# A causal 31-tap depthwise convolution shared out anew between TensorE and VectorE

## The chip, the cores and the metric

One core of a Trainium2 chip runs the whole program. The metric is the device time of one execution in microseconds (us). The engines are called as in the profile: PE is the matrix engine (TensorE), DVE is VectorE, ACT is ScalarE, POOL is GpSimd, SP is SyncE, which here issues nearly all DMAs.

## The reference, cut to what matters

Two layers on 256 tokens of 1024 channels, all in float32. Each layer is a token mixer and then a mixture of experts; layer 0's mixer is the Conformer convolution module, and the change is inside it.

```python
def causal_depthwise_conv(x, w, b):        # w: (31, 1024), one filter for each channel
    y = lax.conv_general_dilated(x, w[:, None, :], window_strides=(1,), padding=[(k - 1, 0)], ...)
    return y + b

def conformer_conv(h, w1, b1, dw, dwb, ln_g, ln_b, w2, b2):
    a, g = jnp.split(h @ w1 + b1, 2, axis=-1)
    v = a * jax.nn.sigmoid(g)
    v = causal_depthwise_conv(v, dw, dwb)
    mu, var = mean and variance of v over the channels
    v = silu((v - mu) * rsqrt(var + EPS) * ln_g + ln_b)
    return v @ w2 + b2
```

Around it: x = x + gate(c) * f(RMSNorm(x) * (1 + scale(c)) + shift(c)). The 14 vectors scale, shift and gate ("parts" 0 to 13) are matrix products of a conditioning vector with 4 MB of weights each. Layer 0's mixer uses parts 0 to 2; its experts use parts 3 to 5. After the mixer a router picks two of 32 experts for each token, and the chosen experts' weights (gate, up, down; 2 MB each) are read from HBM.

## The kernel before, in words

Activations lie with channels on the 128 partitions: a chunk is 128 channels x 256 tokens, and there are eight (`DC`). The instruction streams of the engines are written out by hand, each in program order, with semaphores between them.

The convolution stage runs as follows.

- **GLU projections, PE, L1423.** For m = 0 to 7, 16 products fill one PSUM bank (m % 4) with both halves of chunk m. From m = 4 on PE waits until the bank is read.
- **GLU, ACT L636 and DVE L914.** ACT takes the sigmoid of one half; DVE multiplies it into `vconf[:, m]`, a row of 30 zeros and 256 tokens, and raises `v_ready`.
- **Convolution, DVE, L926 and L930.** `DVE_CHUNKS` (0, 1, 3, 5, 6) are computed one tap per instruction: acc = v shifted by k x weight + acc. `conv_order()` makes the list: two chunks alternate, and GLU m is put in when the list is `GLU_EVERY` x m - `GLU_AHEAD` = 18 m - 3 entries long.
- **Convolution, ACT and POOL.** `POOL_CHUNKS` (2, 4): ACT makes each tap's product (L652) into a ring of eight tiles, POOL adds them (L528), 60 adds.
- **Convolution, PE, L1475.** `PE_CHUNK` 7: 31 products with a diagonal matrix of the tap's weights. POOL builds the 31 diagonals early (L521).
- **Layer norm.** PE makes the mean over the channels (L1486) once all chunks are there; DVE subtracts it (L940); ACT squares (L658); PE sums the squares (L1490); ACT takes the root (L660); DVE the reciprocal (L942); DVE and ACT normalise and apply SiLU (L952, L956, L663, L947); PE multiplies with w2 (L1436, L1443).
- **Modulation parts.** For one part PE runs 16 products of 512 columns, four side by side in 32-column groups of the array (`ada_sum`, L1386), ACT copies the rows out (`ada_rows`, L591), PE sums them into columns (`ada_cols`, L1401), ACT copies those (`ada_back`, L595). For part 2 `ada_sum` and `ada_rows` come right after the GLU projections, `ada_cols` and `ada_back` behind PE's convolution chunk. Part 4 is computed on DVE, after the last SiLU (L857, L859). POOL adds the bias of part 2's step to X (`x_bias`, L539).
- **Parameters.** Small vectors are loaded as rows, transposed by PE (`params`, L1368) and copied by DVE (L831). The fifth such transpose, `params(4, 1)`, stands behind the GLU projections.
- **SP's list.** x, parts 0 and 1, w1 in eight pieces (L371), small vectors, router weights, part 2, w2; then, after all GLU projections, parts 3 and 4, the guess of expert phase 1 (`guess(0, 1)`: the weights of experts 0 to 3, loaded before the router has decided), three pieces of phase 3 into `side` (the third only when POOL has finished its adds), then phase 0, part 5 and so on. After the router, SP loads the chosen experts (L408, L413) in six phases for each turn, into a ring of three buffers.

Of the kernel before, what the change touches and what calls it, by code (L numbers as in the profile page):

```python
# [16 lines left out]
ALU = mybir.AluOpType  # L17
# [3 lines left out]
P = 128  # L21
T = 256
# [30 lines left out]
PAR_TILES = [96, 88, 112, DW_ROWS, DW_ROWS]  # L53
# [39 lines left out]
def trunk(nc, x, c, ada_w, ada_b, norm1_g, norm2_g, cm_w1, cm_b1, cm_dw, cm_dwb, cm_ln_g, cm_ln_b,  # L93
# [4 lines left out]
    with ctx:  # L98
        def sb(name, shape, dt=F32):
            return ctx.enter_context(nc.sbuf_tensor(name, shape, dt))  # L100
# [18 lines left out]
        V = sb("V", [P, DC * (T + TAPS - 1)])  # L119
# [8 lines left out]
        rs = sb("rs", [P, T])  # L128
        gs = sb("gs", [P, DC])
# [60 lines left out]
        vconf = V[:, :].rearrange("p (c t) -> p c t", c=DC)  # L190
# [44 lines left out]
        s_par = [sem(f"s_par{i}") for i in range(5)]  # L235
# [23 lines left out]
        diag_ready, prod_ready, conv_pool = sem("diag_ready"), sem("prod_ready"), sem("conv_pool")  # L259
# [61 lines left out]
        def _(sp):  # L321
# [44 lines left out]
            ada_load(1)  # L366

# [122 lines left out]
        def _(pool):  # L490
            link = Link(pool, pool_link)
            g = nc.gpsimd
            link(g.memset(ident[:], 0.0))
            link(g.memset(ones[:], 1.0))
# [21 lines left out]
            g.memset(vconf[:, :, 0:TAPS - 1], 0.0).then_inc(pad_ready, 1)  # L516


            pool.wait_ge(par_ready, 4)
            for k in range(TAPS):  # L520
                g.tensor_scalar(diag[k], ident[:], pcol(dw_col(k, PE_CHUNK)), None, ALU.mult).then_inc(diag_ready, 1)  # L521

            for n, ch in enumerate(POOL_CHUNKS):
                for k in range(1, TAPS):
                    add = n * (TAPS - 1) + k - 1
                    pool.wait_ge(prod_ready, add + n + 2)
                    pool.wait_ge(conv_pool, add)
                    g.tensor_tensor(B[:, ch, :], B[:, ch, :], prod[add % DC], ALU.add).then_inc(conv_pool, 1)  # L528
# [24 lines left out]
            pool.wait_ge(par_ready, 5)  # L553
# [16 lines left out]
        def _(act):  # L570
# [53 lines left out]
            act.wait_ge(consts, 18)  # L624
# [6 lines left out]
            todo = [(n, k) for n in range(len(POOL_CHUNKS)) for k in range(TAPS)]  # L631
            for m in range(DC):
                act.wait_ge(glu_mm, m + 1)
                if m >= 2:
                    act.wait_ge(v_ready, m - 1)
                a.activation(sg[:, m % 2, :], ps[:, m % 4, T:2 * T], ACT.Sigmoid,  # L636
                             bias=pcol(PAR_A["b1"] + DC + m)).then_inc(sg_ready, 1)
                if m == DC - 1:
                    ada_rows(2)

                for n, k in todo[PRODUCTS * (m - 2):PRODUCTS * (m - 1) if m < DC - 1 else None] if m >= 2 else ():
                    ch = POOL_CHUNKS[n]
                    act.wait_ge(v_ready, ch + 1)
                    w = pcol(dw_col(k, ch))
                    if k == 0:
                        a.activation(B[:, ch, :], vconf[:, ch, 0:T], ACT.Identity, bias=pcol(PAR_A["dwb"] + ch),
                                     scale=w).then_inc(prod_ready, 1)
                    else:
                        add = n * (TAPS - 1) + k - 1
                        if add >= DC:  # L650
                            act.wait_ge(conv_pool, add - DC + 1)
                        a.activation(prod[add % DC], vconf[:, ch, k:k + T], ACT.Copy, scale=w).then_inc(prod_ready, 1)  # L652
# [109 lines left out]
            act.wait_ge(pad_ready, 2)  # L762
# [51 lines left out]
        def _(dve):  # L814
# [3 lines left out]
            dve.wait_ge(consts, 18)  # L818
# [117 lines left out]
            params(4, 1)  # L936
# [26 lines left out]
            dve.wait_ge(par_ready, 5)  # L963
# [389 lines left out]
        def _(pe):  # L1353
            mm = nc.tensor.matmul
            kw = dict(skip_group_check=True)
            pe.wait_ge(consts, 18)
# [103 lines left out]
            ada(1)  # L1460

# [8 lines left out]
            params(4, 1)  # L1470
            ada_sum(2)
            pe.wait_ge(v_ready, PE_CHUNK + 1)
            for k in range(TAPS):
                pe.wait_ge(diag_ready, k + 1)
                last = mm(ps[:, 5, 0:T], diag[k], vconf[:, PE_CHUNK, k:k + T], start=(k == 0), stop=(k == TAPS - 1), **kw)  # L1475
            last.then_inc(conv_mm, 1)
            ada_cols(2)
            pe.wait_ge(par_ready, 5)
            for n, ch in enumerate((*DVE_CHUNKS[:-2], *POOL_CHUNKS, PE_CHUNK, *DVE_CHUNKS[-2:])):
                if ch in DVE_CHUNKS:  # L1480
                    pe.wait_ge(conv_dve, DVE_CHUNKS.index(ch) + 1)
                elif ch in POOL_CHUNKS:
                    pe.wait_ge(conv_pool, (TAPS - 1) * (POOL_CHUNKS.index(ch) + 1))
# [186 lines left out]
            pe.wait_ge(diag_ready, TAPS + 2 * DC)  # L1670
# [59 lines left out]
```

## Time and profile before

| | before |
|---|---|
| median of three runs | 1361.67 us (1358.28 to 1361.9) |
| the profiled execution | 1353.8 us, its span in the trace 1352.1 us |
| PE busy | 987.8 us |
| DVE busy | 632.4 us |
| ACT busy | 385.6 us |
| POOL busy | 128.3 us |
| DMA | 473.04 MB, mean 350 GB/s |
| convolution stage (first GLU projection to the mean) | 39.25 to 148.5 us |

The rows count from the start of the span. A row of the timeline or of the chain begins with its start and its length in us. A PE product of float32 stands in the trace as two records, so "x32" are 16 products. [...] "DMA" in a window is the mean busy share of the 16 DMA engines.

### The profile page before, as it was taken

Reading aid. Unit: us, or ns where it says so; the run is one execution under the profiler, and the core shown is the slowest. Engines: PE = TensorE matmul, PEld = TensorE weight load, DVE = VectorE, ACT = ScalarE, POOL = GpSimd, SP = SyncE. Lnnn points to the kernel's source line nnn. Section 1 sums busy time; section 2 is a strip of 40 time slices with the busy share of each in tenths; the row PEclk is TensorE's granted clock in tenths of the full one; section 3 lists DMA queues with packets and bytes.
Section 4 is the critical chain, followed back from the end, with each engine's and each line's share of the span. In section 5 each row is a group of like instructions: output and inputs, shape, how many; then the busy total and the mean of one; then the engine's idle time right before and its main releaser. Section 6 shows DMA issues by size and latency. Waiting matters only on the chain.

```text
span 1352.1 us, 17657 instructions
## 1 busy us (share of the span) xinstructions
PE 987.8 (73%) x6064; PEld 546.0 (40%) x6064; DVE 632.4 (47%) x1031; ACT 385.6 (29%) x449; POOL 128.3 (9%) x172
## 2 busy tenths in 40 slices
PE   6992997856667767677788988777666767656767
PEld 4772776433222222223236876545222212212315
DVE  2599746522533433444432697551344234334334
ACT  2352331222322322332323252303123222222322
POOL 5185200000000000000000650002000000000000
PEclk8995997878887787898889998879788788889979
DMA  9949348599899799999999977609889999999992
GB/s 357 317 161 417 133 184 346 227 396 405 331 421 422 289 419 422 420 368 407 422 418 398 409 310 316 271 31 422 341 328 423 422 421 422 422 421 422 422 421 89
DMA packets 87813, 473.04 MB, mean 350 GB/s; under 512 B 10936, under 2 KB 21720, under 8 KB 40920
## 3 DMA queue, kind: packets, MB, share of 16 engines
q1 hardware_dynamic: 87176, 472.23, 86.2%
q8 instruction: 26, 0.43, 0.1%
q10 hardware_dynamic: 592, 0.23, 0.1%
q14 instruction: 19, 0.16, 0.0%
HBM read 603.50 MB, written 1.05 MB: 447 GB/s over the span
## 4 chain that ended last, share of the span: by engine, by line
DMA 36%; PE 34%; DVE 18%; SPq 5%; issue 3%; ACT 3%; DVEq 1%; POOL 0%; ACTq 0%
DMA wbuf<-in_moe_w_down 17%; DMA wbuf<-in_moe_w_up 15%; PE ps L1582 11%; PE ps L1617 7%; DVE trio L930 5%; DVE wbuf L1236 3%; DVE wbuf L1239 3%; PE ps L1436 2%; DMA adabuf<-in_ada_w 2%; SPq L413 2%; PE ps L1443 2%; PE ps L1553 2%; PE ps L1559 2%; SPq L460 2%; DVE side L859 1%
## 5 line engine op out<-in xcount | busy, mean ns | idle before, releaser
L1582 PE MATMUL ps<-wbuf,rowsum 128*32 128x512 f32 x2368 | 351.4, 754 | 230.2 <-DVE wbuf L1239 222.1
L709 ACT ACTIVATE wbuf<-wbuf 128x2048 f32 x102 | 194.7, 1912 | 450.9 <-DMA wbuf<-in_moe_w_up 224.8
L1582 PEld LDWEIGHTS ps<-wbuf,rowsum 128*32 128x32 f32 x2368 | 96.7, 152 | 482.3 <-issue 232.9
L1236 DVE COPY wbuf<-wbuf 128x2048 f32 x102 | 125.0, 1226 | 327.7 <-DMA wbuf<-in_moe_w_up 183.8
L1617 PE MATMUL ps<-wbuf,V 128*32 128x512 f32 x1184 | 148.2, 648 | 40.0 <-DVE wbuf L1239 36.4
L1239 DVE COPY wbuf<-wbuf 128x2048 f32 x102 | 125.2, 1227 | 15.0 <-DVE wbuf L1236 9.7
L1617 PEld LDWEIGHTS ps<-wbuf,V 128*32 128x32 f32 x1184 | 38.0, 117 | 139.0 <-issue 86.1
L930 DVE SCALAR_TENSOR_TENSOR trio<-V,par,trio 128x256 f32<-128x256 f32 x150 | 86.7, 634 | 1.1
L1559 PE MATMUL ps<-sg,V 128*128 128x256 f32 x304 | 73.4, 385 | 2.7 <-DVE V L1267 2.7
L1559 PEld LDWEIGHTS ps<-sg,V 128*128 128x128 f32 x304 | 55.2, 191 | 24.4 <-issue 13.9
L547 POOL TENSOR_TENSOR sg<-trio 128x512 f32<-128x512 f32 x4 | 5.1, 1276 | 594.1 <-ACT trio L755 593.9
L1423 PE MATMUL ps<-side,wbuf 128*128 128x256 f32 x256 | 57.2, 387 | 1.4 <-ACT side L618 1.4
L1247 DVE TENSOR_TENSOR V<-V,ps 128x512 f32<-128x512 f32 x19 | 13.1, 688 | 93.0 <-PE ps L1582 93.0
L1423 PEld LDWEIGHTS ps<-side,wbuf 128*128 128x128 f32 x256 | 49.6, 195 | 8.7 <-issue 1.5
L528 POOL TENSOR_TENSOR trio<-trio,side 128x256 f32<-128x256 f32 x60 | 49.5, 825 | 37.2 <-ACT side L652 28.8
L1179 DVE SCALAR_TENSOR_TENSOR rowsum<-iota,valid,trio 128x256 f32<-128x256 f32 x76 | 31.8, 480 | 40.3 <-issue 40.3
L731 ACT ACTIVATE V<-ps 128x512 f32<-128x512 f32 x19 | 11.3, 597 | 114.5 <-PE ps L1617 114.5
L1436 PE MATMUL ps<-trio,wbuf 128*128 128x256 f32 x128 | 30.0, 398 | 10.2 <-DVE trio L1330 8.4
L1600 PEld LDWEIGHTS ps<-ident,V 128*128 128x128 f32 x152 | 37.0, 327 | 0.4
L1600 PE MATMUL ps<-ident,V 128*128 128x128 f32 x152 | 36.5, 383 | 0.0
L1475 PE MATMUL ps<-V,trio 128*128 128x256 f32 x62 | 16.3, 432 | 26.6 <-DVE V L914 26.6
L652 ACT ACTIVATE side<-V,par 128x256 f32<-128x256 f32 x60 | 29.6, 506 | 19.3 <-POOL trio L528 19.3
(327 smaller groups left out, 1059.0 us busy)
## 6 DMA issues: line engine op xcount, KB each, us to landing
wbuf<-in_moe_w_gate SPq DMA_DIRECT2D x168, 1024.0 KB
wbuf<-in_moe_w_up SPq DMA_DIRECT2D x152, 1024.0 KB
wbuf<-in_moe_w_down SPq DMA_DIRECT2D x148, 1024.0 KB
adabuf<-in_ada_w SPq DMA_DIRECT2D x18, 2048.0 KB, 13.3
side<-in_moe_w_up SPq DMA_DIRECT2D x16, 1024.0 KB
wbuf<-in_ada_w SPq DMA_DIRECT2D x3, 4096.0 KB, 19.1
wbuf<-in_cm_w SPq DMA_DIRECT2D x8, 1024.0 KB, 12.1
adabuf<-in_fin_ada_w SPq DMA_DIRECT2D x4, 2048.0 KB, 10.1
```

What stands on the lines that cost most here:

```text
L528: g.tensor_tensor(B[:, ch, :], B[:, ch, :], prod[add % DC], ALU.add).then_inc(conv_pool, 1)
L709: a.activation(piece(l, i, ph, PIECE), piece(l, i, ph, own), ACT.Copy).then_inc(m.lane1, 1)
L930: ins = v.scalar_tensor_tensor(out=acc, in0=vconf[:, ch, k:k + T], scalar=pcol(dw_col(k, ch)), in1=acc, op0=ALU.mult, op1=ALU.add)
L1179: v.scalar_tensor_tensor(out=xg[:, SLOTS * j:SLOTS * (j + 1), :], in0=iota[:, 0:SLOTS].rearrange("p (s o) -> p s o", o=1).to_broadcast([P, ...
L1236: v.tensor_copy(piece(l, i, ph, 2 * PIECE), piece(l, i, ph, own[0])).then_inc(m.lane23, 1)
L1239: v.tensor_copy(piece(l, i, ph, 3 * PIECE), piece(l, i, ph, own[1])).then_inc(m.lane23, 1)
L1423: last = mm(ps[:, bank, off:off + T], w[:, k, col:col + P], src[:, k, :], start=(k == 0), stop=(k == DC - 1), **kw)
L1436: mm(ps[:, n // 2, (n % 2) * T:(n % 2 + 1) * T], w[:, k, n * P:(n + 1) * P], src[:, k, :], start=(k == 0 and n % 2 == 0), stop=False, **kw)
L1559: last = mm(ps[:, ch // 2, (ch % 2) * T:(ch % 2 + 1) * T], dn[:, ch * P:(ch + 1) * P], scat[:, :], start=(first and ch % 2 == 0), stop=Fal ...
L1582: last = mm(ps[SLOTS * j:SLOTS * (j + 1), bank, :], xg[:, SLOTS * j:SLOTS * (j + 1), 4 * h + k], piece(l, i, ph, j * PIECE)[:, k * F:(k + ...
L1600: last = mm(ps[:, 4, k * P:(k + 1) * P], hid[:, k:F:FC], ident[:], start=True, stop=True, **kw)
L1617: last = mm(ps[SLOTS * j:SLOTS * (j + 1), 6 + n, :], hidT[:, 2 * h + k, SLOTS * j:SLOTS * (j + 1)], piece(l, i, 4 + h, j * PIECE)[:, k * D ...
```

## The change

DVE computes four chunks (0 to 3) and PE four (4 to 7); ACT and POOL no longer compute any. A chunk on PE goes in two steps. `shift`: with 32 columns of the identity as weights, PE copies 32 channels of the chunk four times into one PSUM bank, on four groups of 32 partitions, each shifted by one token more; ACT copies the bank to `shifted` (284 columns). That is done for the four groups of 32 channels: 16 products and 4 copies. `conv`: a product now contracts over 4 shifts x 32 channels; the weights of four taps stand on the diagonals of a 128 x 32 tile, and eight such products (`TAPSETS`) with a step of four tokens cover the 31 taps: 32 products of 256 columns for a chunk, four groups side by side. `CONV_STEPS` gives the order of the steps on PE and ACT. DVE builds the weight tiles `taps` ahead of the GLUs from a sixth small parameter tile, which SP loads with eight DMAs ahead of w1 and PE transposes (`params(4, 5, 5)`). GLU m is put into DVE's list at 15 m entries. Part 2's `ada_sum` moves behind the mean, its `ada_cols` behind the variance, and on ACT both of its copies stand between the squares and the root. On SP, part 4's load moves behind the guesses of phase 1 and three pieces of phase 3, which now wait together for PE's last chunk and the sixth transpose. POOL no longer builds diagonals nor adds.

```diff
+GRP = P // 32
+TAPSETS = (TAPS + 3) // 4
+ROW = T + TAPS - 1
...
+        wt, same32 = rs[:, 0:P], rs[:, P:P + 32]
...
+        SHIFTED = T + 4 * TAPSETS - 4
+        shifted = side[:, 0:len(CONV_PE) * GRP * SHIFTED].rearrange("p (m g t) -> p m g t", m=len(CONV_PE), g=GRP)
...
@@ SP @@
             ada_load(1)
+            sp.wait_ge(consts, 19)
+            for u in range(TAPSETS):
+                n = min(4, TAPS - 4 * u)
+                sp.dma_start(ptile[5][16 * u:16 * u + 16, 0:32 * n].rearrange("q (s c) -> q s c", s=n),
+                             cm_dw[0, 4 * u:4 * u + n, CONV_PE[0] * P:(CONV_PE[-1] + 1) * P].rearrange("s (q c) -> q s c", c=32)
+                             ).then_inc(s_par[5], 16)
...
             ada_load(3)
+            guess(0, 1)
+            sp.wait_ge(conv_mm, len(CONV_PE))
+            sp.wait_ge(par_mm, 6)
+            guess_aside(0, 3, (0, 1, 2))
             ada_load(4)
-            guess(0, 1)
-            sp.wait_ge(par_mm, 5)
-            guess_aside(0, 3, (0, 1))
-            sp.wait_ge(conv_pool, (TAPS - 1) * len(POOL_CHUNKS))
-            guess_aside(0, 3, (2,))
@@ POOL @@
-            for k in range(TAPS):
-                g.tensor_scalar(diag[k], ident[:], pcol(dw_col(k, PE_CHUNK)), None, ALU.mult).then_inc(diag_ready, 1)
-            for n, ch in enumerate(POOL_CHUNKS):
-                for k in range(1, TAPS):
...
-                    g.tensor_tensor(B[:, ch, :], B[:, ch, :], prod[add % DC], ALU.add).then_inc(conv_pool, 1)
@@ ACT @@
-                if m == DC - 1:
-                    ada_rows(2)
...
-            ada_back(2)
-            act.wait_ge(conv_mm, 1)
-            a.activation(B[:, PE_CHUNK, :], ps[:, 5, 0:T], ACT.Identity, bias=pcol(PAR_A["dwb"] + PE_CHUNK)).then_inc(conv_pe, 1)
+            for what, i in CONV_STEPS:
+                if what == "shift":
+                    for g in range(GRP):
+                        act.wait_ge(shift_mm, GRP * i + g + 1)
+                        a.activation(shifted[:, i, g, :], ps[:, SHIFT_BANKS[i][g], 0:SHIFTED], ACT.Copy).then_inc(shifted_ready, 1)
+                else:
+                    act.wait_ge(conv_mm, i + 1)
+                    a.activation(B[:, CONV_PE[i], :], ps[:, CONV_BANKS[i], 0:T], ACT.Identity,
+                                 bias=pcol(PAR_A["dwb"] + CONV_PE[i])).then_inc(conv_pe, 1)
...
+            ada(2)
             act.wait_ge(var_mm, 1)
@@ DVE @@
+            params(4, 5, 5)
+            dve.wait_ge(par_ready, 5)
+            link(v.tensor_reduce(same32[:, :], ident[:, :].rearrange("p (s c) -> p c s", c=32), AX.X, ALU.add))
+            for m, dst in enumerate(taps):
+                v.tensor_tensor(dst, same32[:, :].rearrange("p (g u c) -> p g u c", g=1, u=1).to_broadcast([P, GRP, TAPSETS, 32]),
+                                wt[:, :].rearrange("p (u m g o) -> p m g u o", u=TAPSETS, m=len(CONV_PE), o=1)[:, m]
+                                .to_broadcast([P, GRP, TAPSETS, 32]), ALU.mult).then_inc(taps_ready, 1)
@@ PE @@
+            params(4, 5, 5)
...
-            params(4, 1)
-            ada_sum(2)
...
-            ada_cols(2)
+            def shift(i):
+                for g, bank in enumerate(SHIFT_BANKS[i]):
+                    if GRP <= GRP * i + g < 2 * GRP:
+                        pe.wait_ge(v_ready, GRP + bank + 1)
+                    elif i >= 2:
+                        pe.wait_ge(shifted_ready, SHIFT_FREE[i][g])
+                    at = CONV_PE[i] * ROW
+                    if g == 0:
+                        pe.wait_ge(v_ready, min(CONV_PE[i] + 2, DC))
+                    for k in range(4):
+                        last = mm(ps[32 * k:32 * k + 32, bank, 0:SHIFTED], ident[:, 32 * g:32 * g + 32],
+                                  V[:, at + k:at + k + SHIFTED], start=True, stop=True, **kw)
+                    last.then_inc(shift_mm, 1)
+            def conv(i):
+                pe.wait_ge(taps_ready, i + 1)
+                pe.wait_ge(shifted_ready, GRP * (i + 1))
+                for u in range(TAPSETS):
+                    for g in range(GRP):
+                        last = mm(ps[32 * g:32 * g + 32, CONV_BANKS[i], 0:T], taps[i][:, g, u, :],
+                                  shifted[:, i, g, 4 * u:4 * u + T], start=(u == 0), stop=(u == TAPSETS - 1), **kw)
+                last.then_inc(conv_mm, 1)
+            for what, i in CONV_STEPS:
+                (shift if what == "shift" else conv)(i)
+            params(5, 1, 3)
...
+            ada_sum(2)
...
+            ada_cols(2)
             ada_sum(3)
@@ constants @@
-DVE_CHUNKS, POOL_CHUNKS, PE_CHUNK = (0, 1, 3, 5, 6), (2, 4), 7
-GLU_EVERY, GLU_AHEAD = 18, 3
+DVE_CHUNKS, CONV_PE = (0, 1, 2, 3), (4, 5, 6, 7)
+CONV_STEPS = (("shift", 0), ("shift", 1), ("conv", 0), ("shift", 2), ("conv", 1), ("shift", 3), ("conv", 2), ("conv", 3))
+SHIFT_BANKS = ((4, 5, 6, 7), (0, 1, 2, 3), (5, 6, 7, 0), (2, 3, 5, 6))
+SHIFT_FREE = (None, None, (4, 4, 4, 5), (8, 8, 9, 10))
+CONV_BANKS = (4, 1, 7, 0)
+GLU_EVERY, GLU_AHEAD = 15, 0
```

## Rows read from the trace of the kernel before

**Rows 1.** The page: span, shares of the chain by engine, one costly group.

```profile
span 1352.1 us, 17657 instructions
...
DMA 36%; PE 34%; DVE 18%; SPq 5%; issue 3%; ACT 3%; DVEq 1%; POOL 0%; ACTq 0%
...
L731 ACT ACTIVATE V<-ps 128x512 f32<-128x512 f32 x19 | 11.3, 597 | 114.5 <-PE ps L1617 114.5
```

**Rows 2.** Chain of work, 0 to 330 us: start, length, what.

```profile
39.25 8.89 PE ps L1423 x32
...
126.42 0.41 DVE V L914
126.87 16.33 PE ps L1475 x62
143.20 1.68 PE ps L1401 x16
144.88 3.58 PE ps L1486 x16
148.48 0.70 DVE trio L940
149.20 0.64 ACT trio L658
149.88 3.73 PE ps L1490 x16
153.64 0.48 ACT rs L660
...
158.92 14.05 PE ps L1436 x64
```

**Rows 3.** Timeline of PE: start, length, line, operands, idle before and its releaser.

```profile
59.63 36.85 PE L1423 MATMUL ps<-side,wbuf 128*128 128x256 f32 x170
...
96.60 3.64 PE L1386 MATMUL ps<-adabuf,cb 128*32 128x512 f32 x32
126.87 16.33 PE L1475 MATMUL ps<-V,trio 128*128 128x256 f32 x62 [26.63 <-DVE V L914]
```

**Rows 4.** Timeline of DVE, convolution taps: one chunk, two chunks, two beside POOL.

```profile
49.73 6.73 DVE L930 SCALAR_TENSOR_TENSOR trio<-V,par,trio 128x256 f32<-128x256 f32 x13
...
57.49 4.83 DVE L930 SCALAR_TENSOR_TENSOR trio<-V,par,trio 128x256 f32<-128x256 f32 x12
...
73.91 13.54 DVE L930 SCALAR_TENSOR_TENSOR trio<-V,par,trio 128x256 f32<-128x256 f32 x16
```

**Rows 5.** Windows: us, busy PE, PEld, DVE, ACT, POOL, PEclk, DMA, GB/s.

```profile
96.60:100.30 3.70, 3.64 (x33) 0.94 (x32) 3.56 (x5) 2.39 (x5) 3.09 (x5) 1.00 0.72 244
...
120.00:126.00 6.00, 0.00 (x0) 0.00 (x0) 6.00 (x12) 0.00 (x0) 2.94 (x4) 0.50 1.02 426
...
204.00:210.00 6.00, 6.00 (x28) 5.86 (x28) 2.94 (x16) 0.00 (x0) 0.00 (x0) 0.50 1.04 423
```

**Rows 6.** Timeline of SP: issues of small loads.

```profile
48.89 0.32 SPq L355 DMA_DIRECT2D side<-in_rg_cw  x1
...
49.72 0.76 SPq L379 DMA_DIRECT2D wgr<-in_moe_wr  x1
```

**Rows 7.** Line L371, the w1 pieces: issue ns min/median/max, landing.

```profile
L371 SPq DMA_DIRECT2D wbuf<-in_cm_w x8: 2833/3152/10277, 10.3 to 41.1; - x8
...
DMA to landing us min/median/max: 11.8/12.1/21.6
```

**Rows 8.** Timeline of DVE: the hole ahead of GLU 0, and operations of 1024.

```profile
48.77 0.48 DVE L914 SCALAR_TENSOR_TENSOR V<-ps,par,sg 128x256 f32<-128x256 f32 x1 [10.29 <-ACT sg L636]
...
164.89 9.21 DVE L859 SCALAR_TENSOR_TENSOR V<-adabuf,small,V 128x1024 f32<-128x1024 f32 x7
```

**Rows 9.** Timeline of PE, first expert turn: column-tiled products of 512.

```profile
253.66 3.62 PE L1582 MATMUL ps<-side,rowsum 128*32 128x512 f32 x32
```

**Rows 10.** Timeline of ACT: a copy from PSUM, and part 4's copy before a root.

```profile
144.99 0.47 ACT L655 ACTIVATE trio<-ps,par 128x256 f32<-128x256 f32 x1
...
194.17 0.18 ACT L595 ACTIVATE modraw<-ps 128x8 f32<-128x8 f32 x1 [2.51 <-PE ps L1401]
194.37 1.28 ACT L608 ACT_TABLE_LOAD   x1
195.66 0.47 ACT L608 ACTIVATE rs<-ps,eps 128x256 f32<-128x256 f32 x1
```

**Rows 11.** Timeline of DVE in layer 1: with and without POOL's bias step.

```profile
786.45 3.11 DVE L1303 SCALAR_TENSOR_TENSOR trio<-V,par,trio 128x256 f32<-128x256 f32 x6
...
793.43 2.45 DVE L1303 SCALAR_TENSOR_TENSOR trio<-V,par,trio 128x256 f32<-128x256 f32 x6
```

**Rows 12.** Timeline of POOL: that bias step.

```profile
782.08 8.27 POOL L539 TENSOR_SCALAR X<-X,gb 128x256 f32<-128x256 f32 x8
```

**Rows 13.** Windows (as rows 5): just ahead of the first expert turn.

```profile
234.00:240.00 6.00, 3.56 (x16) 3.26 (x14) 5.28 (x17) 2.37 (x2) 0.00 (x0) 0.50 0.00 1
```

**Rows 14.** Chain of work: the first load that the expert turns wait for.

```profile
255.64 18.62 DMA wbuf<-in_moe_w_down
```

More of the change, by code:

```diff
@@ L202, in trunk @@
                    for part, o in ((1, 16384), (3, 0), (11, 0))}
-        ptile = [side[:, 0:P] if i == 1 else C[:, i, 0:P] for i in range(5)]
-        diag = [t[:, i // 2, (i % 2) * P:(i % 2 + 1) * P] for t in (C, Dd) for i in range(2 * DC)]
-        prod = [spare[:, i * T:(i + 1) * T] for i in range(DC)]
+        ptile = [side[:, 5 * D:5 * D + P] if i == 1 else C[:, i, 0:P] for i in range(6)]
+        SHIFTED = T + 4 * TAPSETS - 4
+        shifted = side[:, 0:len(CONV_PE) * GRP * SHIFTED].rearrange("p (m g t) -> p m g t", m=len(CONV_PE), g=GRP)
+        taps = [t[:, i * 4:i * 4 + 4, :].rearrange("p c t -> p (c t)").rearrange("p (g u c) -> p g u c", g=GRP, u=TAPSETS)
+                for t in (C, Dd) for i in range(2)]
         aside = [side, adabuf[:, :, :, :].rearrange("p h k n -> p (h k n)")]
@@ L234, in trunk @@
         s_x = sem("s_x")
-        s_par = [sem(f"s_par{i}") for i in range(5)]
+        s_par = [sem(f"s_par{i}") for i in range(6)]
         s_router = sem("s_router")
@@ L258, in trunk @@
         conv_dve, conv_mm, conv_pe = sem("conv_dve"), sem("conv_mm"), sem("conv_pe")
-        diag_ready, prod_ready, conv_pool = sem("diag_ready"), sem("prod_ready"), sem("conv_pool")
+        diag_ready, shift_mm, shifted_ready, taps_ready = (sem(n) for n in (
+            "diag_ready", "shift_mm", "shifted_ready", "taps_ready"))
         mean_mm, cen_ready, csq_ready, var_mm, z_ready = sem("mean_mm"), sem("cen_ready"), sem("csq_ready"), sem("var_mm"), sem("z_ready")
@@ L493, in _ @@
             link(g.memset(ident[:], 0.0))
+            g.memset(ptile[5], 0.0).then_inc(consts, 1)
             link(g.memset(ones[:], 1.0))
@@ L628, in _ @@
             norm_out(0, 0)
-            todo = [(n, k) for n in range(len(POOL_CHUNKS)) for k in range(TAPS)]
             for m in range(DC):
@@ L761, in _ @@
                     ada_back(9)
-            act.wait_ge(pad_ready, 2)
+            act.wait_ge(pad_ready, 3)
             for n in range(DC):
@@ L962, in _ @@
             ada_rows(4)
-            dve.wait_ge(par_ready, 5)
+            dve.wait_ge(par_ready, 6)
             lam = pcol(PAR_B["lam"], DC)
@@ L1355, in _ @@
             kw = dict(skip_group_check=True)
-            pe.wait_ge(consts, 18)
+            pe.wait_ge(consts, 19)
             pe.wait_ge(s_x, 16)
@@ L1469, in _ @@
             pe.wait_ge(root_ready, 1)
-            params(4, 1)
-            ada_sum(2)
[L1472 to L1476, printed above, removed]
-            ada_cols(2)
-            pe.wait_ge(par_ready, 5)
-            for n, ch in enumerate((*DVE_CHUNKS[:-2], *POOL_CHUNKS, PE_CHUNK, *DVE_CHUNKS[-2:])):
+            pe.wait_ge(cols_ready, 2)
@@ L1480, in _ @@
+            params(5, 1, 3)
+            for n, ch in enumerate((0, 1, 4, 2, 3, 5, 6, 7)):
                 if ch in DVE_CHUNKS:
                     pe.wait_ge(conv_dve, DVE_CHUNKS.index(ch) + 1)
-                elif ch in POOL_CHUNKS:
-                    pe.wait_ge(conv_pool, (TAPS - 1) * (POOL_CHUNKS.index(ch) + 1))
-                else:
+                else:
+                    pe.wait_ge(conv_pe, CONV_PE.index(ch) + 1)
+                if n == 0:
                     pe.wait_ge(conv_pe, 1)
@@ L1668, in _ @@
             experts(1, None)
-            pe.wait_ge(diag_ready, TAPS + 2 * DC)
+            pe.wait_ge(diag_ready, 2 * DC)
             for ch in range(DC):
```

43 lines of the change are left out of this document (13 added, 30 removed).

## Prediction, made before the changed kernel was run

> **What bounds the kernel now.** I read the chain of work first. Over the whole run DMA, PE and DVE share it [rows 1], but in this kernel a share says little: it goes stage by stage. From 49 us to 126.8 us the chain is DVE with convolution taps and GLU products. At 126.42 it passes the last GLU product (chunk 7), then 16.33 us of PE for the 31 taps of PE's one chunk, 1.68 us for the column sums of part 2, 3.58 us for the mean. DVE subtracts the mean, PE sums the squares (3.73), ACT takes the root at 153.64, and PE's next projection starts at 158.92 [rows 2]. PE itself had finished all GLU projections at 96.5 (from 39.25 on, 8.9 us for the first m and then (96.5 - 48.1)/7 = 6.9 for each), and after one modulation sum it stood idle for 26.6 us until DVE reached GLU 7 [rows 2, 3]. DVE was late because five chunks are its own and because of POOL: with POOL quiet a tap costs 4.83/12 = 0.40 us where two chunks alternate; while POOL adds, 13.54/16 = 0.85 us [rows 4]. [...]
>
> **PE up to the convolution.** The GLU projections stay as they are and end at 96.5. The sum of part 2 (3.64 us, [rows 3]) leaves this place. New is a parameter transpose ahead of GLU 0. It needs the eight small DMAs that SP now issues behind part 1's load and ahead of the w1 pieces. SP is moved by 8 issues of 0.3 to 0.8 us, and the w1 pieces queue behind 496 runs of 128 bytes. The nearest load (the router weights) has 1024 such runs and was issued in 0.76 us [rows 6]. The first w1 piece landed at 10.3 + 21.6 = 32 us, the next some 3 us behind it [rows 7], and GLU 0 started at 39.25 behind ACT, so about 4 us of delay are covered. I take 0; if the runs went one after another rather than spread, it could be up to 5 us. On DVE the new work ahead of GLU 0 is a copy, a small reduce and four products of 1024 elements. The nearest row is 9.21 us for seven two-input operations of 1024, 1.3 each, so 5.6 us in all, in a hole of 10.29 us: hidden, 4.7 us spare [rows 8].
>
> **DVE's four chunks.** 124 taps and 8 GLU products instead of 155 and 8, with no POOL adds beside them. Between two GLUs now stand 14 taps: 14 x 0.40 + 0.45 = 6.1 us, less than PE's 6.9. So DVE waits for PE, not the reverse; GLU 7 is done at 96.5 + 0.6 (sigmoid) + 0.5 = 97.6 instead of 126.8. Then 26 taps are left, 12 at 0.40 and 14 of a chunk alone at 0.52 (6.73/13, [rows 4]): 12 us, DVE ends at 109.6. The cover for that is PE, which ends later.
>
> **PE's four chunks.** Per chunk 16 shift products (four 32-column groups beside each other, 284 columns) and 32 convolution products (256 columns). The trace has this form only with 512 columns: 16 products in 3.62 us [rows 9], 0.905 us for a round of four. A product that uses the whole array costs 6.9/16 = 0.431 us for 256 columns in the GLU projections, so 0.862 for 512, and a round of four tiled ones has only 0.043 us on top of it. I keep that overhead as fixed: a round with 256 columns is 0.905 - 0.431 = 0.474 us, one with 284 columns 0.905 - 0.384 = 0.521. Chunk: 8 x 0.474 + 4 x 0.521 = 5.88 us; four chunks 23.5. Bounds: in proportion to columns it is 22.5 us; if a round costs the same however few its columns (held by loads of weights or by issue), 48 rounds x 0.905 = 43.4 us. I take 23.5, near the proportional end, because the row at 512 columns is within 5% of the whole array's rate.
>
> [...]
>
> Gaps within: the copies of the shifted rows on ACT. 256 columns from PSUM cost 0.47 us, 512 columns 0.60 [rows 1, 10], so 0.48 each, four per chunk, 1.9 us; the order puts shift 1 (2.1 us) ahead of conv 0, and a convolution of 3.9 us ahead of every later one that needs a copy. Shift 1's last group waits for GLU 7, at 97.6, when shift 0 ends at 98.6. So nothing waits. Convolution ends at 96.5 + 23.5 = 120.0; a transpose 0.2; eight mean products 3.6 [rows 2], the last chunk's ACT copy hidden behind the first seven. Mean at 123.8, where before it was 144.88 + 3.58 = 148.46: **24.7 us earlier**.
>
> **What the tail gives back.** (a) The sum of part 2 now follows the mean: 3.64 us of PE, where PE waited 1.44 us for the squares before (149.88 less 148.46, [rows 2]). Variance is 2.1 us later relative to the mean. (b) ACT now handles part 2's rows and columns ahead of the root. The column sums on PE follow the variance: 1.68 us; then ACT copies (0.18), loads its table (1.28) and only then starts the root. This very sequence is in the trace later, at 194.17, 194.37 and 195.66 [rows 10]; at the old place the table load lay beside PE's variance. So 3.2 us more. The 1.68 us that left the stretch before the mean is already counted there. (c) POOL's bias step on X (about 0.94 us x 8) used to lie beside DVE's idle; now it starts with part 2's columns and overlaps the reciprocal and the first normalised chunks. The nearest pair: six DVE operations cost 3.11 us with POOL's bias step beside them (8.27 us) and 2.45 without [rows 11, 12]. On 3 to 4 us of DVE work that is 0.6 us, bounds 0 and 3 (if it doubled as beside the adds). Sum given back: 2.1 + 3.2 + 0.6 = **5.9 us**.
>
> **Queues moved past.** SP asks for part 4's load only behind the third phase's three pieces, and that load waits for the sum of part 2, at about 126 to 128; lands by 138. DVE wants it after the last SiLU, 21 us behind the mean, at 146: hidden, 8 us spare. The pieces of phase 3 wait for conv 3 and the transpose at 120.6, before for POOL at about 123.7. Phase 0's guess waits for part 3's sum (about 137) and lands near 148, long ahead of the router. All later loads hang on events that move along. DMA was idle (0.00, 1 GB/s) in 234 to 240, right ahead of the first expert turn, so no guess was late there; from 255 on the turns hang on loads that are asked for from the route on (first 18.62 us of w_down) [rows 13, 14]. I therefore let the gain pass through whole.
>
> **Sum.** -24.7 + 5.9 = -18.8 us. Profiled execution: 1353.8 - 18.8 = 1335.0. The median of the three runs, 1361.67, lies 7.9 above the profiled one; the shift applied to it gives **1342.9 us**.
>
> **Rivals.**
> 1. The overhead of a round does not stay fixed when columns halve, but in the middle: four chunks 27 to 36 us. For it: every product brings its own weight load and 32 columns of weights are now used for half the work. Against: the small overhead at 512. Gives 3.5 to 12.5 more than the forecast, 1346 to 1355.
> 2. A round costs the same whatever its columns: 43.4 us, mean at 143.7, 4.8 us earlier, with 5.9 given back: +1.1, 1362.8. No change.
> 3. [...] The trace has a stretch that is fully busy and yet on the low clock: router logits and transposes, 204 to 210, 6.00 us busy at 0.50 [rows 5]. If the column-tiled products count as that light, the convolution takes 47.0 us and the mean 7.2: mean at 150.9, +2.4, with 5.9 it is +8.3: 1370.0. The kernel is slower than before from a convolution of 42.3 us on (23.5 + 18.8). Against: the same tiled form ran at 1.00 in 96.6 to 100.3 [rows 5], and PE comes in warm from the GLUs.
> 4. The change does not do what it says: DVE stays last. It would need a tap above 0.46 us between GLUs without POOL, and the rows with POOL quiet say 0.40. Were all taps at the 0.52 of a single chunk, the 98 taps and 7 GLU products ahead of GLU 7 would take 54.6 us from 48.8 on, and PE's second chunk would wait until 104, 5 us more than forecast: 1348.
>
> **How the numbers follow.** Forecast 0.76 (1338 to 1347 by itself), rival 1 0.11, rival 2 0.05, rival 3 0.05, rival 4 0.03. The range: below, proportional cost (-1.0), no contention (-0.6) and the run to run scatter of some 4 us give 1335; above it takes in rival 1 up to 1354. Within 0.3% (4.1 us, about what a measurement of this kernel can tell from no change) are rival 2 and scatter: 0.07. Slower by more: 0.06. Faster: 0.87.
>
> **What would show it.** Right: GLU 7 on DVE at about 97.6; PE without idle from 39 to 124 at clock 1.00; convolution rounds of 0.47 us; DVE's last tap about 110; mean at 124; root 10.5 us behind the mean (before 5.2) with a table load right ahead of it; first expert turn 18 us earlier and from there the same. Wrong: rounds of 0.6 us or more, a low clock in 97 to 120, GLU 0 later than 49, PE waiting for shifted rows, or DMA busy right up to the first expert turn.

## The result, and the profile after

The changed kernel takes 1341.09 us (median of four runs, 1336.44 to 1341.38) where the kernel before took 1360.01 beside it: a ratio of 0.9854 (0.983 to 0.9878). The forecast was 1342.9. Taken again later with six runs it had 1340.59 beside 1357.51, 0.9878 (0.9849 to 0.9907). So the gain is 17 to 19 us. The forecast gain of 18.8 us lies at the upper end of that. For the profiled execution itself the forecast was 1335.0, and it took 1341.38: this pair is only 12.4 us apart.

The profiled execution took 1341.38 us, its span 1339.6. The chain of work after, in the stretch that answers to [rows 2]:

```profile
40.50 57.65 PE ps L1424 x256
98.14 3.96 PE ps L1486 x63
102.11 3.45 PE ps L1495 x64
105.56 1.92 PE ps L1486 x32
...
112.84 6.91 PE ps L1495 x113
119.75 0.39 PE ps L1369 x2
120.13 3.49 PE ps L1509 x16
123.62 3.57 PE ps L1387 x32
127.19 3.65 PE ps L1514 x16
130.85 1.69 PE ps L1402 x16
132.75 1.28 ACT L654
134.05 0.48 ACT rs L654
...
139.60 15.74 PE ps L1437 x64
```

From 40.5 to 132.5 the chain is now PE without a break. L1486 is the shift step, L1495 the convolution step, L1509 the mean, L1387 part 2's sum, L1514 the variance, L1402 part 2's columns, L654 the root with its table load right ahead of it, and L1437 the w2 projection.

The timeline of DVE after, answering to [rows 4]: 14 taps between two GLU products (L915), then a wait for ACT, which waits for PE.

```profile
91.78 0.48 DVE L915 SCALAR_TENSOR_TENSOR V<-ps,par,sg 128x256 f32<-128x256 f32 x1 [0.83 <-ACT sg L638]
92.18 5.62 DVE L931 SCALAR_TENSOR_TENSOR trio<-V,par,trio 128x256 f32<-128x256 f32 x14
98.69 0.48 DVE L915 SCALAR_TENSOR_TENSOR V<-ps,par,sg 128x256 f32<-128x256 f32 x1 [0.88 <-ACT sg L638]
99.09 12.13 DVE L931 SCALAR_TENSOR_TENSOR trio<-V,par,trio 128x256 f32<-128x256 f32 x26
```

| mark, us from the span's start | before | after | after less before |
|---|---|---|---|
| GLU 0 begins on PE | 39.25 | 40.50 | +1.25 |
| GLU 7 begins on DVE | 126.34 | 98.69 | -27.65 |
| PE's convolution ends | 143.2 | 119.75 | -23.5 |
| mean ready | 148.46 | 123.62 | -24.84 |
| root begins | 153.64 | 134.05 | -19.59 |
| w2 projection begins | 158.92 | 139.60 | -19.32 |
| its first half ends | 172.97 | 155.34 | -17.63 |
| first expert turn begins | 241.77 | 222.81 | -18.96 |
| norm behind layer 0's experts begins | 714.76 | 702.05 | -12.71 |
| span | 1352.1 | 1339.6 | -12.5 |

At the first expert turn this pair of executions is as far apart as the first pair of medians. In the expert turns of layer 0, where the two kernels issue the same work, the profiled execution after lost 6.3 us again; the last run below shows a part of what that is.

### The profile page after: what moved, and what is told of

It reads as the page before. It is cut to its first block, busy times and chain, and to the rows that moved or that the text cites. A ratio compares the mean times of both kernels' runs of the same rounds, so it can differ in the third digit from the quotient of the medians.

```text
span 1339.6 us, 18052 instructions
## 1 busy us (share of the span) xinstructions
PE 1000.0 (75%) x6388; PEld 549.9 (41%) x6388; DVE 599.5 (45%) x1006; ACT 363.7 (27%) x406; POOL 58.8 (4%) x83
## 4 chain that ended last, share of the span: by engine, by line
PE 43%; DMA 34%; DVE 13%; SPq 4%; issue 3%; ACT 2%; DVEq 1%; ACTq 0%
DMA wbuf<-in_moe_w_down 15%; DMA wbuf<-in_moe_w_up 15%; PE ps L1607 13%; PE ps L1642 8%; PE ps L1424 4%; DVE wbuf L1240 3%; DVE wbuf L1237 3%; PE ps L1437 2%; DMA adabuf<-in_ada_w 2%; PE ps L1584 2%; PE ps L1444 2%; SPq L426 2%; PE ps L1578 2%; SPq L473 1%; DMA wbuf<-in_ada_w 1%
## 5 line engine op out<-in xcount | busy, mean ns | idle before, releaser
L1607 PE MATMUL ps<-wbuf,rowsum 128*32 128x512 f32 x2368 | 355.2, 761 | 233.3 <-DVE wbuf L1240 225.3
L1584 PEld LDWEIGHTS ps<-sg,V 128*128 128x128 f32 x304 | 55.3, 191 | 25.2 <-issue 14.8
L931 DVE SCALAR_TENSOR_TENSOR trio<-V,par,trio 128x256 f32<-128x256 f32 x120 | 50.9, 481 | 1.0
L1437 PE MATMUL ps<-trio,wbuf 128*128 128x256 f32 x128 | 32.3, 420 | 12.6 <-DVE trio L1331 9.4
L1437 PEld LDWEIGHTS ps<-trio,wbuf 128*128 128x128 f32 x128 | 27.2, 214 | 18.0 <-issue 13.5
L1578 PEld LDWEIGHTS ps<-trio 128*128 128x128 f32 x128 | 30.9, 336 | 3.3 <-issue 3.3
L1578 PE MATMUL ps<-trio 128*128 128x256 f32 x128 | 32.1, 409 | 0.0
## 6 DMA issues: line engine op xcount, KB each, us to landing
wbuf<-in_cm_w SPq DMA_DIRECT2D x8, 1024.0 KB, 12.5
```

The lines of the kernel that those rows point to most:

```text
L931: ins = v.scalar_tensor_tensor(out=acc, in0=vconf[:, ch, k:k + T], scalar=pcol(dw_col(k, ch)), in1=acc, op0=ALU.mult, op1=ALU.add)
L1437: mm(ps[:, n // 2, (n % 2) * T:(n % 2 + 1) * T], w[:, k, n * P:(n + 1) * P], src[:, k, :], start=(k == 0 and n % 2 == 0), stop=False, **kw)
L1578: last = mm(ps[:, b, (k % 2) * T:(k % 2 + 1) * T], htok[:, a, k:D:DC], pick[half][:, a, :], start=(a == 0 and k % 2 == 0), stop=(a == TT - ...
L1584: last = mm(ps[:, ch // 2, (ch % 2) * T:(ch % 2 + 1) * T], dn[:, ch * P:(ch + 1) * P], scat[:, :], start=(first and ch % 2 == 0), stop=Fal ...
L1607: last = mm(ps[SLOTS * j:SLOTS * (j + 1), bank, :], xg[:, SLOTS * j:SLOTS * (j + 1), 4 * h + k], piece(l, i, ph, j * PIECE)[:, k * F:(k + ...
```

## The experiments

**POOL's adds put back.** 60 adds of 128x256 beside the taps, on a tile that nothing reads meanwhile; ACT copies part 2's rows only when they have ended, which was never what it waited for. ACT's products stay left out.

```diff
+            pool.wait_ge(cols_ready, 2)
+            pool.wait_ge(v_ready, 3)
+            for k in range(60):
+                pool.wait_ge(extra, k)
+                g.tensor_tensor(rowsum[:, 0:T], rowsum[:, 0:T], rowsum[:, T:2 * T], ALU.add).then_inc(extra, 1)
...
+            act.wait_ge(extra, 60)
```

> The changed kernel with 60 POOL adds of 128x256 put back beside the convolution, from the third GLU product on; their result goes nowhere. It tests whether the faster taps of DVE come from POOL being quiet. Theory: two alternating taps cost 0.85 us again, 14 taps and a GLU product 12.3 us instead of 6.9, GLU 7 comes at about 121 instead of 98.7, PE waits for it, the mean comes at 140 to 146: some 20 us more, about as slow as the kernel before. Rival (the gain came from handing chunks to PE, and the adds are covered): DVE has 9 us to spare, at most 3 us more.

Measured: 1362.02 us, 21 more than the changed kernel beside it, and 1.0034 (1.001 to 1.0057) of the kernel before. In its DVE timeline the first line is a group between two GLU products with the adds beside it, the second the tail after they have ended:

```profile
88.48 11.81 DVE L938 SCALAR_TENSOR_TENSOR trio<-V,par,trio 128x256 f32<-128x256 f32 x14
...
120.56 12.12 DVE L938 SCALAR_TENSOR_TENSOR trio<-V,par,trio 128x256 f32<-128x256 f32 x26
```

The same 14 taps took 5.62 us above. PE waits again, 9.93 us the longest:

```profile
112.89 3.07 PE L1493 MATMUL ps<-V,ident 128*32 128x284 f32 x24 [9.93 <-DVE V L922]
```

GLU 7 begins at 120.17, the mean is ready at 144.20. Counted from GLU 0 the mean comes after 104.1 us, in the changed kernel after 83.1: the 21 us of the whole time. The theory holds; DVE's 9 us of slack behind its last tap (8.96 us of waiting in the changed kernel) do not help, since GLU 7 is what PE waits for. The adds alone, without ACT's products, are enough to slow the taps to 0.84 us.

**The kernel before without POOL's work.** ACT's products and POOL's adds for chunks 2 and 4 left out but for the first tap.

```diff
-            todo = [(n, k) for n in range(len(POOL_CHUNKS)) for k in range(TAPS)]
+            todo = [(n, 0) for n in range(len(POOL_CHUNKS))]
...
-            for n, ch in enumerate(POOL_CHUNKS):
-                for k in range(1, TAPS):
```

> The kernel before with the 60 products of ACT and the 60 adds of POOL for chunks 2 and 4 left out (only their first tap is computed); DVE keeps its five chunks and PE its one. Theory (of what held the kernel before): with POOL quiet two alternating taps cost 0.40 us instead of 0.85, 16 taps and a GLU product 6.9 us, so GLU 7 comes near 100 instead of 126, PE's chunk ends near 116 and DVE's last tap becomes the last, about 117; the mean at about 121: 25 to 28 us less than the kernel before. So nearly all that the change won could be had by taking POOL off, were its two chunks for nothing. Rival (five chunks on DVE are the bound whatever POOL does): 5 us less.

Measured, GLU 7 and the taps behind it on DVE, and the mean on PE:

```profile
101.16 0.47 DVE L908 SCALAR_TENSOR_TENSOR V<-ps,par,sg 128x256 f32<-128x256 f32 x1
101.56 16.89 DVE L924 SCALAR_TENSOR_TENSOR trio<-V,par,trio 128x256 f32<-128x256 f32 x39
...
118.66 5.41 PE L1480 MATMUL ps<-trio,onesd 128*128 128x256 f32 x16 [1.64 <-DVE par L825]
```

PE's chunk runs from 101.69 to 115.3, and the mean is ready at 124.07. From GLU 0 that is 84.0 us, before 109.2: 25.2 less, at the low end of the 25 to 28 expected. It came 3 us behind the expected 121, partly because the eight mean products took 5.41 us at a granted clock of 0.68 (PEclk in a window: TensorE's clock as a share of the full one), in the kernel before 3.58 at 1.00. The whole time, 1367.91 us, can't be compared: the router chose differently, and PE ran 2496 records of the expert line instead of 2368, one turn more. What follows: making chunks 2 and 4 on ACT and POOL cost the kernel before 25 us through DVE; that POOL's adds do the slowing is what the run above shows. The change could take them off because PE can carry two more chunks, and one of DVE's, for less than that.

**PE's chunks without the tiled form.** 31 products over the whole array for each of the four chunks, no shift steps. The weights are not those of the single taps, so only the time up to the mean is read.

```diff
...
-                for u in range(TAPSETS):
-                    for g in range(GRP):
-                        last = mm(ps[32 * g:32 * g + 32, CONV_BANKS[i], 0:T], taps[i][:, g, u, :],
-                                  shifted[:, i, g, 4 * u:4 * u + T], start=(u == 0), stop=(u == TAPSETS - 1), **kw)
+                for k in range(TAPS):
+                    last = mm(ps[:, CONV_BANKS[i], 0:T], taps[i][:, 0, 0:4, :].rearrange("p u c -> p (u c)"),
+                              vconf[:, CONV_PE[i], k:k + T], start=(k == 0), stop=(k == TAPS - 1), **kw)
```

> The changed kernel with PE's four chunks computed the old way: 31 products of 256 columns that use the whole array, no shift steps and no copies of them. The weights are not those of the single taps, so the convolution of these four chunks is wrong and the router may choose other experts: only the time up to the mean is read. Theory (what PE gains comes from the tiled form: 4 taps by 32 channels in a product, four products side by side): a chunk costs 31 x 0.431 = 13.4 us instead of 5.4, four 53.4 instead of 21.6, the mean comes some 32 us later, 7 us later than in the kernel before. Rival (PE is not what ends last there): under 10 us later.

Its PE timeline, the convolution in place of 21.6 us:

```profile
98.41 53.72 PE L1494 MATMUL ps<-V,trio 128*128 128x256 f32 x248
...
152.15 3.65 PE L1508 MATMUL ps<-trio,onesd 128*128 128x256 f32 x16
```

From GLU 0 the mean comes after 115.1 us: 32.0 more than the changed kernel, 5.9 more than before. Without the tiled form, with four chunks on PE, the mean would come later than in the kernel before. A chunk is 13.4 us so and 5.4 in the changed kernel, shift steps and all.

**The steps one behind the other.**

```diff
-CONV_STEPS = (("shift", 0), ("shift", 1), ("conv", 0), ("shift", 2), ("conv", 1), ("shift", 3), ("conv", 2), ("conv", 3))
+CONV_STEPS = tuple((what, i) for i in range(4) for what in ("shift", "conv"))
```

> The changed kernel with the steps of PE's convolution one behind the other (shift 0, conv 0, shift 1, conv 1, ...) instead of one shift ahead. Theory: each convolution waits for ACT's last copy of its own shift, about 0.2 + 0.47 us, and ACT's copies lag a little behind the products: 0.6 to 1.2 us a chunk, 2.5 to 5 us in all. Shift 0 can run ahead of the last GLU product as before. Rival (copies keep pace with the products): under 1 us in all.

```profile
104.07 2.12 PE L1486 MATMUL ps<-V,ident 128*32 128x284 f32 x32
106.81 3.66 PE L1495 MATMUL ps<-side,trio 128*32 128x256 f32 x64 [0.61 <-ACT side L644]
```

Each convolution waits 0.61 us for ACT's last copy; with what is lost at each break (3.66 us for a chunk instead of 3.45) the mean comes 3.5 us later from GLU 0 (86.6 against 83.1). The whole time, 1342.71 us, is 0.9902 (0.9869 to 0.9935) of the kernel before; that overlaps the changed kernel's 0.9878 (0.9849 to 0.9907) and settles nothing. By the stage's own marks one shift step ahead is worth about 3.5 us, within what was expected.

**Products of 128 columns.** To find the overhead of a tiled round.

```diff
-                    for g in range(GRP):
...
+                    for h in (0, P):
+                        for g in range(GRP):
+                            last = mm(ps[32 * g:32 * g + 32, CONV_BANKS[i], h:h + P], taps[i][:, g, u, :],
+                                      shifted[:, i, g, 4 * u + h:4 * u + h + P], start=(u == 0 and h == 0),
+                                      stop=(u == TAPSETS - 1), **kw)
```

> The changed kernel with every convolution product cut in two of 128 columns: 64 instead of 32 for a chunk, the same columns in all, twice the loads of weights. It asks for the overhead of a column-tiled round, which was forecast at 0.043 us and measured at none (3.45 us for 8 rounds of 256 columns is 0.431). Theory (weights load in the shadow of running products as long as they fit): a round of 128 columns streams 0.216 us; eight loads of 32 columns, 0.93/32 = 0.03 us each by the windows, just exceed it with 0.23: 3.45 to 4.0 us a chunk, 0 to 2 us in all. Rival (a fixed 0.043 us on a round): 16 more rounds and 0.6 to 0.7 us more a chunk, 3 us in all. Rival (a fixed cost for each product as its issue): a chunk 5 us or more, over 6 us in all.

```profile
101.53 3.67 PE L1496 MATMUL ps<-side,trio 128*32 128x128 f32 x126
105.71 0.38 PE L1496 MATMUL ps<-side,trio 128*32 128x128 f32 x2 [0.51 <-issue]
105.83 2.17 PE L1486 MATMUL ps<-V,ident 128*32 128x284 f32 x32
107.74 2.82 PE L1496 MATMUL ps<-side,trio 128*32 128x128 f32 x93
113.02 2.13 PE L1496 MATMUL ps<-side,trio 128*32 128x128 f32 x34 [2.46 <-issue]
```

Neither theory: the convolution took 27.4 us instead of 21.6, but not by dearer rounds. PE stood still three times, 3.2 us in all and 2.46 us the longest, for nothing that the profile names. Most of the rest is the clock: the granted clock was 1.00 up to the longest stop, 0.50 in 113.0 to 115.2 and 0.80 in 115.2 to 117.6. The whole time was 1343.87 us, 0.9902 (0.9869 to 0.9934) of the kernel before. I took these stops for a late supply of instructions and held back the loads that run at that time.

```diff
+            sp.wait_ge(conv_mm, len(CONV_PE))
             ada_load(3)
             guess(0, 1)
-            sp.wait_ge(conv_mm, len(CONV_PE))
```

> The run with convolution products of 128 columns again, with the loads that follow the GLU projections (part 3 and the first guess, 8 MB) held back until PE's last chunk is done. In that run a round took 0.231 us as its weight loads ask, but PE stood three times for 3.2 us in all, the longest 2.5 us, waiting for nothing that the profile names, while the DMA engines were 90% busy. [...]

Its PE timeline, and the DMA view of 97 to 121 us:

```profile
102.03 3.68 PE L1496 MATMUL ps<-side,trio 128*32 128x128 f32 x128
...
112.84 7.17 PE L1496 MATMUL ps<-side,trio 128*32 128x128 f32 x256
```

```profile
DMA packets 5, 0.08 MB, mean 3 GB/s; under 512 B 0, under 2 KB 0, under 8 KB 0
...
q8 instruction: 5, 0.08, 1.6%
```

The stops are gone. The convolution takes 21.8 us, below the 22.5 to 23.5 that I expected without stops, and hardly more than the 21.6 with 256 columns (3.68 and 7.17 against 3.64 and 7.09): the loads of weights are hidden even at 128 columns (7.14 us on PEld for the 256 records, beside the products' 7.17). Five packets of the instruction queue are all that moved here; in the run before it moved four, which shared the engines with 8.39 MB of loads in 97 to 121 us, and the engines were 99% busy in 110.5 to 113.0, during the longest stop. That the stops were waits for such a packet is the reading that fits both runs; no row names the packet that PE waited for, and this run is one execution. Holding the loads back is no gain by itself: 1356.06 us beside 1361.06 for the kernel before, one execution each, since part 4's weights then land late: the chain runs through the load of their last part from 128.9 to 161.6 us, and DVE is done with part 4 at 166.9 instead of 155.0.

**The root ahead of part 2's columns.**

```diff
-            ada(2)
+            ada_rows(2)
             act.wait_ge(var_mm, 1)
             a.activation(rs[:, :], ps[:, 5, T:2 * T], ACT.Sqrt, bias=eps[:, 0:1]).then_inc(ln_root, 1)
+            ada_back(2)
```

> One part of the change undone in half: ACT copies part 2's rows, takes the root of the variance, and only then copies part 2's columns, instead of doing both ahead of the root. Theory (the tail gave back 3.2 us by this order): the root starts 7.3 us behind the mean instead of 10.4, its table load lies beside the variance again, the w2 projection starts about 3.2 us earlier, PE's hole of 3.2 us ahead of it is gone, and with it the slow start of the projection (15.7 us after the hole, 14.05 in the kernel before without one): 3.2 to 4.9 us less than the changed kernel. Rival (PE's own work is the bound there): no difference.

Its ACT timeline, with the table load beside the variance again:

```profile
127.85 1.28 ACT L654 ACT_TABLE_LOAD   x1
130.44 0.47 ACT L654 ACTIVATE rs<-ps,eps 128x256 f32<-128x256 f32 x1 [1.30 <-PE ps L1515]
132.11 0.18 ACT L598 ACTIVATE modraw<-ps 128x8 f32<-128x8 f32 x1 [1.20 <-PE ps L1403]
```

The root begins 7.3 us behind the mean (123.1), in the changed kernel 10.4. The w2 projection begins without a hole and takes 14.08 us instead of 15.74. From GLU 0 its first half ends 4.5 us earlier than in the changed kernel taken beside it (109.9 against 114.4). 1332.69 us, 0.9842 (0.9805 to 0.9879) of the kernel before. That is 7.9 us less than the changed kernel, more than the 3.2 to 4.9 expected; the stage explains 4.5, and the two intervals overlap (0.9849 to 0.9907 for the changed kernel).

**And part 2's sum on DVE.** In the hole between DVE's last tap and the mean.

```diff
@@ ada_acc @@
+            if part == 2:
+                return rowsum[:, :]
@@ ACT @@
-            ada(2)
             act.wait_ge(var_mm, 1)
             a.activation(rs[:, :], ps[:, 5, T:2 * T], ACT.Sqrt, bias=eps[:, 0:1]).then_inc(ln_root, 1)
+            ada_back(2)
@@ DVE, behind the taps @@
+            ada_rows(2)
@@ PE @@
-            ada_sum(2)
@@ constants @@
-ADA_DVE = (4, 7, 9, 10, 11, 12)
+ADA_DVE = (2, 4, 7, 9, 10, 11, 12)
```

> As the run with the root first, and part 2's sum leaves PE: DVE computes it (8 operations of 1024, 10 us) in the hole of 9 us between its last tap and the mean. Theory: the variance needs no longer wait for 3.6 us of part 2's sum, so the root starts 5.2 us behind the mean as in the kernel before; the w2 projection starts about 5 us earlier than in the changed kernel; with its slow start gone 5 to 7 us less than the changed kernel. DVE ends the part about 121.5, 2 us ahead of the mean; if that cover is too thin, the mean or the centring comes up to 2 us later. Rival (root and variance are off the path): no difference.

```profile
108.95 0.75 DVE L853 TENSOR_SCALAR rowsum<-adabuf,small 128x1024 f32<-128x1024 f32 x1
109.74 9.21 DVE L855 SCALAR_TENSOR_TENSOR rowsum<-adabuf,small,rowsum 128x1024 f32<-128x1024 f32 x7
118.98 0.25 DVE L828 COPY par<-ps 128x88 f32<-128x88 f32 x1
121.49 2.48 DVE L944 TENSOR_TENSOR trio<-trio,ps 128x512 f32<-128x512 f32 x4 [2.26 <-PE ps L1512]
```

DVE is done 2.3 us ahead of the mean. The root begins 5.2 us behind it, as in the kernel before. From GLU 0 the projection's first half ends 7.0 us earlier than in the changed kernel (107.4 against 114.4). 1327.57 us: 0.9789 (0.9759 to 0.982) of the kernel before, and 13.0 less than the changed kernel beside it, where 5 to 7 were expected. This is the fastest version here. The stage explains 7 of the 13; the rest lies in the stretch that the next run is about.

**The changed kernel again.**

> The changed kernel once more, as the reference for its variants. Theory: the part up to the first expert turn repeats within 1 us (mean about 123.6 us, first expert turn about 222.8 us) and the ratio to the kernel before is 0.985. The first profiled pair differed by only 12.4 us although the first expert turn came 19 us earlier; 6 us went in the expert turns of layer 0, where PE ran more products on the low clock. If that is chance, this profile shows another distribution of it; if the change causes it, the same turns are slow again.

The stretch repeats, but GLU 0 began at 38.30 instead of 40.50. From GLU 0 the mean takes 82.7 us (83.1 the first time). Of the 2.2 us, 1.7 are the clock of part 1's sum and columns: 5.01 and 1.95 us here at 0.72 and 1.00, 6.24 and 2.39 there at 0.58 and 0.78. The other 0.5 is part 1's load, after which the sum began at 28.80 here and at 29.32 there. From the first expert turn to the norm behind layer 0's experts the profiled executions took, with the same number of expert products in each: 473.0 us (before), 479.2 (after), 481.9 (after again), 472.6 (root first), 469.6 (part 2 on DVE), 479.8 (adds back), 478.6 (128 columns), 477.8 (in sequence), 482.8 (128 columns, loads held back). The first profiled pair lost most of its 6 us in one stretch; its chain after, and the counterpart of its first, second and last line before:

```profile
588.35 6.63 PE ps L1607 x32
600.38 7.05 PE ps L1642 x64
612.54 6.53 PE ps L1607 x32
...
633.82 6.08 PE ps L1607 x31
```

```profile
605.34 3.67 PE ps L1582 x32
614.43 7.05 PE ps L1617 x64
...
639.28 3.72 PE ps L1582 x32
```

The distance goes from 17.0 us over 14.05 to 5.5 (and is back at 12.5 at 657.5). Sixteen products of the same shape and the same data took 6.6 and 3.7 us; the windows, after and before, show the level they ran on, PEclk being the third figure from the end:

```profile
588.30:595.00 6.70, 6.66 (x33) 1.47 (x33) 0.59 (x1) 1.91 (x1) 0.00 (x0) 0.54 0.95 399
612.50:619.10 6.60, 6.56 (x36) 1.67 (x40) 2.45 (x2) 1.91 (x1) 0.00 (x0) 0.56 1.01 425
633.80:640.00 6.20, 6.18 (x33) 1.52 (x34) 0.57 (x1) 1.33 (x1) 0.00 (x0) 0.60 1.02 428
```

```profile
605.30:609.00 3.70, 3.66 (x33) 1.21 (x33) 0.59 (x1) 1.31 (x1) 0.00 (x0) 1.00 1.02 432
639.20:643.00 3.80, 3.67 (x32) 1.19 (x32) 0.03 (x1) 0.00 (x0) 0.00 (x0) 1.00 1.01 423
```

Which groups between two loads fall on the low clock differs from run to run, and with it whether PE or the next load ends last. In this stretch the clock is part of the difference; that it is all of it, or of the spread of 13 us, is not shown. Nor can nine executions settle whether an earlier end of the stage shifts the turns on average, and so the other 6 us of the version with part 2 on DVE stay open.

## Why the prediction was right, and where its steps missed

The time (1342.9 against 1341.09 and 1340.59) and its direction were right, and so was what was to be last. That the two are only 1.8 and 2.3 us apart is in part luck: the mean's time came out by errors that cancelled, and single executions of one kernel lie 5 us and more apart.

- **What bounds the kernel now.** Right: GLU 7 on DVE, slowed by POOL, and behind it PE's own chunk, which began at a granted clock of 0.50 (126.9 to 131.0; 1.00 from 133.0 on) after PE had stood for 26.6 us. The run with the adds back gives 21 us to it, and the kernel before without ACT's and POOL's chunks 25.
- **PE up to the convolution.** I had taken 0, and it was covered. The small DMAs' issue was mis-sized: SP took 9.70 us for the eight (10.40 to 20.15), not 0.3 to 0.8 each; the w1 pieces were still in time, since GLU 0 waited for ACT. DVE's weight tiles took 4.63 us for 5.6. Of the 1.25 us at GLU 0 about 0.9 are clock (part 1's sum and columns took 6.24 and 2.39 us, at a granted clock of 0.58 and 0.78, before 5.77 and 1.95, the columns at 1.00) and 0.3 part 1's load, which landed that much later.
- **DVE's four chunks.** Right: GLU 7 done at 99.17, 97.6 forecast, and the 1.25 us of the later start with 0.4 of slower GLU projections explain the difference; 5.62 us for 14 taps; the last tap at 111.2, 109.6 forecast.
- **PE's four chunks.** Mis-sized: 21.6 us instead of 23.5, below the lower bound of 22.5. The step "a round of four tiled ones has only 0.043 us on top. I keep that overhead as fixed" was wrong: a round costs 3.45/8 = 0.431 us with 256 columns and 1.92/4 = 0.48 with 284, what one whole-array product of as many columns costs. Four rounds in a row of 3.62 us [rows 9] carry the end of the burst, once, not an overhead for each round. The chain of the kernel before shows it, had I set two lengths side by side:

```profile
375.28 7.05 PE ps L1617 x64
```

  Against 3.64 for 32 records that is 3.41 us for four more rounds, 0.853 each. The 1.9 us that this was too dear, and the 1.25 us at GLU 0 with 0.4 of slower GLU projections, cancelled: the mean came at 123.62 for 123.8. That is luck. Four tiles of 256 columns run in the time of one whole-array product, 4.0x, and four of 128 columns in (7.17 - 3.68)/16 = 0.218 us, half of that.
- **The tail.** Right in mechanism and size: (a) 2.1 us (variance begins 3.57 behind the mean, before 1.42); (b) root at +10.43, 10.5 forecast, and the run with the root first takes 3.1 of it away; (c) POOL's bias step cost 0.3, not 0.6 (5.55 us from root to projection, before 5.28; DVE's first three operations there took 0.78 and 0.92 us for 0.69 and 0.73). Sum 5.5 for 5.9.
- **Not foreseen.** PE's hole of 3.17 us ahead of the w2 projection. After it the projection took 15.74 us for 14.05, at a granted clock of 0.79 in its first 8 us:

```profile
139.60:147.60 8.00, 8.00 (x29) 6.78 (x30) 7.86 (x17) 3.30 (x6) 2.10 (x2) 0.79 1.02 422
```

  The gain at that point is 17.6 us. Four profiled executions with that hole have 15.74; the one with 128 columns had the hole, 3.19 us, and 14.05 at a clock of 1.00. So a hole of that length is a risk, not a price. The router's first products then ran less on the low clock (4.72 us for 6.06 before) and gave 1.3 back.
- **Passing the gain through whole.** Right: 18.96 us at the first expert turn, and the DMA engines idle ahead of it (0.00 busy in 217.0 to 222.8). The sign named for it, "from there the same", missed in the profiled pair, where 6.3 us were lost in layer 0's turns: the stage to the norm behind them spreads by 13 us over nine executions.
- **Rivals.** 1 and 2 are out: a round costs less than forecast, even at 128 columns, and the 27 to 36 us of rival 1, an estimate of mine that no row gives, were 21.6. 3 is out: PEclk was 1.00 in 98.1 to 119.7, not 0.50, as in 60.0 to 98.1, where the GLU projections run. 4 is out: DVE waits for PE's products, through ACT's sigmoid, 0.83 to 0.88 us ahead of a GLU product.

## What to carry to other kernels

Before giving work to POOL beside DVE, work out what its operations cost DVE: here 60 adds that took two chunks off DVE doubled every tap that ran beside them (0.40 us to 0.85), and having those chunks off DVE cost 25 us. If a product uses a quarter of the array's columns, four of them side by side are the way to get the rest (here 0.431 us for four, and the same for one whole-array product); price them by two bursts of different length, not by one. And when work is moved out of a stretch, look at what stands in the queue ahead of the next short step on the path: three microseconds of copies and a table load ahead of one root were over half of the 5.5 us that the tail gave back.

## What the runs showed of the hardware that I had not expected

- Column-tiled products with 32 columns of weights stream with no visible overhead: 0.431 us a round of four with 256 columns, 7.17 us for 32 rounds of 128.
- PE stopped for up to 2.46 us in a dense stretch with twice the instructions while the DMA engines were 99% busy, and not at all with them quiet. In the changed kernel, with 192 products in 21.6 us and the DMA engines 96% busy, it did not stop. That PE waited for its own instructions is a reading, not shown.
- The expert turns of layer 0, identical work, took 469.6 to 482.8 us in nine executions; in one stretch of the first pair groups of 16 products took 6.6 us at a granted clock of 0.54 to 0.60 and 3.7 at 1.00. A single execution can't tell a change of 6 us in this kernel; the stage's own marks can.
